# An MoE encoder block, the last microseconds: clock-keeping matmuls, the last weight transfer and the final residual rearranged

**Trace summary.** One profiled execution on the slowest core, in us unless ns is written; L12 is line 12 of the kernel. 1 busy time (PEld: TensorE's weight loads), 2 busy tenths in 40 slices (PEclk: granted clock), 3 DMA queues, 4 the chain that ended last, 5 costly groups with the idle time before them and its releaser, 6 DMA issues.

```text
span 1187.3 us, 17723 instructions
## 1 busy us (share of the span) xinstructions
PE 969.6 (82%) x7026; PEld 399.9 (34%) x7027; DVE 258.8 (22%) x551; ACT 188.7 (16%) x338; POOL 42.6 (4%) x33
## 2 busy tenths in 40 slices
PE   4979998989999676666799996667878799879976
PEld 3564765433333121221233331222222233323322
DVE  1166634411211111111112111111111112212113
ACT  1101524111111111111111111111111111211112
POOL 1070012000000000000000000000000000000000
PEclk8899998899999878879999998879989899999998
DMA  9987675898999999999999999999999993999995
GB/s 349 348 297 286 241 263 193 344 416 342 419 418 418 419 417 418 417 418 418 417 418 418 418 418 418 418 418 418 418 417 418 418 418 124 420 418 418 418 416 206
DMA packets 83955, 448.51 MB, mean 378 GB/s; under 512 B 4340, under 2 KB 6460, under 8 KB 51068
## 3 DMA queue, kind: packets, MB, share of 16 engines
q1 hardware_dynamic: 82684, 445.77, 92.8%
q0 software_dynamic: 832, 2.39, 0.6%
q10 hardware_dynamic: 416, 0.00, 0.0%
HBM read 447.09 MB, written 1.06 MB: 377 GB/s over the span
## 4 chain that ended last, share of the span: by engine, by line
SPq 44%; PE 35%; DMA 11%; DVE 4%; issue 4%; ACT 1%; DVEq 0%; ACTq 0%
SPq L294 43%; DMA mem<-in_w_gu_dram 9%; PE ps L791 8%; PE ps L769 4%; PE ps L813 4%; PE ps L503 2%; PE ps L604 2%; PE ps L809 2%; PE ps L446 2%; DMA cst<-in_consts_dram 1%; PE ps L521 1%; PE ps L456 1%; PE ps L495 1%; PE ps L737 1%; PE ps L632 1%
## 5 line engine op out<-in xcount | busy, mean ns | idle before, releaser
L769 PE MATMUL ps<-mem 128*32 128x512 f32 x1472 | 214.4, 724 | 99.1 <-DMA mem<-in_w_gu_dram 99.1
L791 PE MATMUL ps<-mem 128*64 128x512 f32 x896 | 201.0, 602 | 23.5 <-DMA mem<-in_w_gu_dram 23.5
L769 PEld LDWEIGHTS ps<-mem 128*32 128x32 f32 x1472 | 45.6, 122 | 246.9 <-DMA mem<-in_w_gu_dram 155.6
L791 PEld LDWEIGHTS ps<-mem 128*64 128x64 f32 x896 | 64.8, 138 | 152.6 <-issue 112.5
L1295 DVE TENSOR_SCALAR mem<-ps 64x512 f32<-64x512 f32 x23 | 15.7, 683 | 454.1 <-PE ps L769 454.1
L1007 ACT ACTIVATE mem<-mem 128x512 f32<-128x512 f32 x37 | 23.3, 630 | 510.1 <-DVE mem L1295 314.2
L813 PE MATMUL ps<-mem 128*64 128x512 f32 x448 | 99.2, 595 | 4.3 <-DVE mem L1309 4.3
L809 PE MATMUL ps<-mem 128*32 128x512 f32 x736 | 85.9, 597 | 19.2 <-DMA mem<-in_w_down_dram 10.0
L737 PE MATMUL ps<-mem 64*128 64x512 f32 x296 | 76.3, 635 | 0.0
L1300 DVE TENSOR_SCALAR mem<-ps 128x512 f32<-128x512 f32 x14 | 9.7, 692 | 283.9 <-PE ps L791 283.9
L681 PE MATMUL ps<-mem 128*128 128x64 bf16 x1824 | 66.5, 194 | 0.0
(11 more groups left out here) (208 smaller groups left out, 681.4 us busy)
## 6 DMA issues: line engine op xcount, KB each, us to landing
mem<-in_w_gu_dram SPq DMA_DIRECT2D x128, 2048.0 KB, 25.6
mem<-in_w_down_dram SPq DMA_DIRECT2D x64, 2048.0 KB, 30.6
mem<-in_w_ada_dram SPq DMA_DIRECT2D x11, 2048.0 KB, 12.5
mem<-in_w_in_dram SPq DMA_DIRECT2D x3, 2048.0 KB, 19.1
mem<-in_w_o_dram SPq DMA_DIRECT2D x1, 4096.0 KB, 17.8
mem<-in_w_ada_dram SPq DMA_DIRECT2D x2, 1024.0 KB, 18.8
mem<-rows POOLq DMA_DIRECT2D x4, 512.0 KB, 5.7
mem<-in_w_in_dram SPq DMA_DIRECT2D x1, 1664.0 KB, 20.1
```

What stands on the lines that cost most here:

```text
L769: last = mm(ps[FEW * g:FEW * g + FEW, GATE, :], xgT[:, kk * SLOT:kk * SLOT + FEW], weights(m, u)[:, k, 512 * g:512 * g + 512], start=False ...
L791: last = mm(ps[SLOT * g:SLOT * g + SLOT, GATE + bank, :], xgT[:, kk * SLOT:(kk + 1) * SLOT], weights(m, u)[:, k, bank * F + 512 * g:bank * ...
```

**Timings so far.**

- time, median of 3 runs: 1189.17 us (1188.56 to 1189.89)
- profiled execution: time, span of the core: 1189.33 us, 1187.3 us
- TensorE busy: 969.6 us (82%)
- VectorE / ScalarE / GpSimd busy: 258.8 / 188.7 / 42.6 us
- HBM traffic: 448.51 MB, mean 378 GB/s, 418 GB/s in most slices of the experts' stage
- clock-keeping matmuls after the last expert, combine's first: 1175.32 us, 1176.37 us
- first output store issued: 1182.95 us

**Task.**

```python
h = _rmsnorm(x, g_pre_ffn[l]) * (1 + sc2[:, None, :]) + sh2[:, None, :]
f = _moe(h, w_router[l], b_router[l], w_gu[l], b_gu[l], w_down[l], b_down[l])
x = x + gt2[:, None, :] * _rmsnorm(f, g_post_ffn[l])

# in _moe, per expert:
gu = xb @ w_gu[eb] + b_gu[eb]
gate = jnp.minimum(gu[:, :D_EXPERT], SWIGLU_LIMIT)
up = jnp.clip(gu[:, D_EXPERT:], -SWIGLU_LIMIT, SWIGLU_LIMIT)
glu = gate * jax.nn.sigmoid(gate * SWIGLU_ALPHA)
return ((up + 1) * glu) @ w_down[eb] + b_down[eb]
```

**Change tried.** For the last expert, clock-keeping matmuls run only before the first of the two down units (one instead of three in all), and the one after the last expert is gone. The last down unit comes in two transfers of 1 MB with a semaphore each, and TensorE waits for the second one only before the third of its four slices. At the end, products and squares are made by bank: VectorE multiplies the far bank by gt2 while ScalarE squares the near one, then they change over; VectorE adds the two sums of squares, ScalarE takes the root. VectorE then takes the reciprocals and, for both halves of the tokens, makes the multiplication by the reciprocal and the residual add in one instruction from SBUF. GpSimd has no part in it.

```diff
--- before.py
+++ after.py
@@ -229,7 +229,7 @@
 
         L = {n: sem("in_" + n) for n in (
             "x", "c", "cst", "bada", "gain", "gcol", "wq", "wkv", "relb", "bgu", "adaA", "adaB", "winA", "winQ", "winK",
-            "winV", "gt1", "wo", "sh2", "sc2", "gt2", "rows", f"bc{GT1}", f"bc{SH2}", f"bc{SC2}", f"bc{GT2}", "wr", "bd")}
+            "winV", "gt1", "wo", "sh2", "sc2", "gt2", "rows", f"bc{GT1}", f"bc{SH2}", f"bc{SC2}", f"bc{GT2}", "wr", "bd", "dn_end")}
         for n in ("adaA", "adaB", "gt1", "sh2", "sc2", "gt2"):
             L[n] = (L[n], sem("in_" + n + "_end"))
         L["adaB"] += (sem("in_adaB_last"),)
@@ -242,7 +242,7 @@
             "lg_ps", "g_exp", "gate_ok", "M_ok", "G_ok", "cnt_ps", "nb_ok", "end_ps", "je_ok", "row_ps", "tab_ok", "pos_ok", "GT_ps",
             "GT_sb", "chain_v", "chain_a", "chain_p",
             "sel_ok", "selG_ok", "gath_ps", "xg_ok", "gate_ps", "glu_ok", "comb_ps", "selT_ps", "selT_sb", "gm_ok", "sig_ok", "act_ok",
-            "actT_ps", "actT_sb", "y_sb", "f_rms", "res_mul", "res_sum", "res_ok", "stored")}
+            "actT_ps", "actT_sb", "y_sb", "f_rms", "sq_near", "sq_far", "u_far", "ssq_ok", "rstd_ok", "res_ok", "stored")}
         arrived = [sem(f"unit_arrived{u}") for u in range(RING)]
         used = [sem(f"unit_used{u}") for u in range(UNITS)]
 
@@ -292,6 +292,12 @@
             else:
                 src = dn_v[bass.ds(e, 1), :, 4 * (u - GU_UNITS):4 * (u - GU_UNITS) + 4, :]
             sp.dma_start(weights(m, u), src.rearrange("a p k n -> p (a k) n")).then_inc(arrived[place(m, u)], 16)
+
+        def load_halves(sp, e, m):
+
+            src = dn_v[e:e + 1, :, KC // 2:, :].rearrange("a p k n -> p (a k) n")
+            sp.dma_start(weights(m, UNITS - 1)[:, 0:2, :], src[:, 0:2, :]).then_inc(arrived[place(m, UNITS - 1)], 16)
+            sp.dma_start(weights(m, UNITS - 1)[:, 2:4, :], src[:, 2:4, :]).then_inc(L["dn_end"], 16)
 
         block = ctx.enter_context(nc.Block())
 
@@ -367,14 +373,17 @@
                     if isinstance(e, int) and e + ahead >= E:
                         break
                     sp.wait_ge(used[u], jobs_done)
-                    load(sp, e + ahead, (m + ahead) % TURN, nu)
+                    if isinstance(e, int) and (e + ahead, nu) == (E - 1, UNITS - 1):
+                        load_halves(sp, E - 1, (m + ahead) % TURN)
+                    else:
+                        load(sp, e + ahead, (m + ahead) % TURN, nu)
 
             with sp.Fori(0, E // TURN) as turn:
                 for m in range(TURN):
                     follow(turn * TURN + m, m)
             follow(E // TURN * TURN, 0)
             for t in range(TH):
-                sp.wait_ge(S["res_sum" if t == 0 else "res_ok"], 1)
+                sp.wait_ge(S["res_ok"], t + 1)
                 sp.dma_start(out_v[:, t, :], out_sb[:, t, :]).then_inc(S["stored"], 16)
             sp.wait_ge(S["stored"], 16 * TH)
 
@@ -432,8 +441,6 @@
                     nc.gpsimd.tensor_tensor(h2[:, t, :], h2[:, t, :], hb[:, t, i, :],
                                             ALU.subtract).then_inc(S["hb_sub"], 1)
 
-            pool.wait_ge(S["res_mul"], 1)
-            nc.gpsimd.tensor_tensor(out_sb[:, 0, :], out_sb[:, 0, :], xs[:, 0, :], ALU.add).then_inc(S["res_sum"], 1)
 
 
         @block.tensor
@@ -798,10 +805,12 @@
             def down(turn, m, few, ends):
 
                 for d in range(2):
-                    if ends:
-                        keep_clock(1 + d, TR)
+                    if ends and d == 0:
+                        keep_clock(1, TR)
                     pe.wait_ge(arrived[place(m, GU_UNITS + d)], arrival(turn, m, GU_UNITS + d))
                     for k in range(4):
+                        if ends and (d, k) == (1, 2):
+                            pe.wait_ge(L["dn_end"], 16)
                         g, j = divmod(4 * d + k, 4)
                         for n in range(2):
                             if few:
@@ -855,7 +864,6 @@
                     expert(turn, m)
             for m in range(E % TURN):
                 expert(E // TURN, m, m == E % TURN - 1)
-            keep_clock(1, TR)
             total = pe.value_load(tab[0:1, T_J + E:T_J + E + 1], min_val=E, max_val=JOBS)
             pe.wait_ge(S["y_sb"], total)
             pe.wait_ge(S["selT_sb"], total)
@@ -1015,9 +1023,13 @@
             a(spare, eps, ACT.Sqrt)
             for t in range(TH):
                 act.wait_ge(S["comb_ps"], t + 1)
-                link(a(ring[:, 0, t * D:(t + 1) * D].rearrange("p (n c) -> p n c", n=2), ps[:, 2 * t:2 * t + 2, :],
-                       ACT.Square, accum_out=ssq[:, t:t + 1]))
-                a(rms[:, t:t + 1], ssq[:, t:t + 1], ACT.Sqrt, bias=eps, scale=1.0 / D).then_inc(S["f_rms"], 1)
+                a(ring[:, 0, 2 * t * 512:(2 * t + 1) * 512], ps[:, 2 * t, :], ACT.Square,
+                  accum_out=ssq[:, 2 * t:2 * t + 1]).then_inc(S["sq_near"], 1)
+                act.wait_ge(S["u_far"], t + 1)
+                a(ring[:, 0, (2 * t + 1) * 512:(2 * t + 2) * 512], ps[:, 2 * t + 1, :], ACT.Square,
+                  accum_out=ssq[:, 2 * t + 1:2 * t + 2]).then_inc(S["sq_far"], 1)
+                act.wait_ge(S["ssq_ok"], t + 1)
+                a(rms[:, t:t + 1], ssq[:, 4 + t:5 + t], ACT.Sqrt, bias=eps, scale=1.0 / D).then_inc(S["f_rms"], 1)
 
 
         @block.vector
@@ -1311,16 +1323,20 @@
 
 
             for t in range(TH):
+                dve.wait_ge(S["comb_ps"], t + 1)
+                v.tensor_tensor(out_sb[:, t, 512:D], ps[:, 2 * t + 1, :], bc[GT2][:, 512:D], ALU.mult).then_inc(
+                    S["u_far"], 1)
+                dve.wait_ge(S["sq_near"], t + 1)
+                link(v.tensor_tensor(out_sb[:, t, 0:512], ps[:, 2 * t, :], bc[GT2][:, 0:512], ALU.mult))
+                dve.wait_ge(S["sq_far"], t + 1)
+                v.tensor_tensor(ssq[:, 4 + t:5 + t], ssq[:, 2 * t:2 * t + 1], ssq[:, 2 * t + 1:2 * t + 2],
+                                ALU.add).then_inc(S["ssq_ok"], 1)
+            for t in range(TH):
                 dve.wait_ge(S["f_rms"], t + 1)
-                link(v.reciprocal(rstd[:, t:t + 1], rms[:, t:t + 1]))
-                last = v.scalar_tensor_tensor(out_sb[:, t, :].rearrange("p (n c) -> p n c", n=2),
-                                              ps[:, 2 * t:2 * t + 2, :], rstd[:, t:t + 1],
-                                              bc[GT2].rearrange("p (n c) -> p n c", n=2), ALU.mult, ALU.mult)
-                if t == 0:
-                    last.then_inc(S["res_mul"], 1)
-                else:
-                    link(last)
-                    v.tensor_tensor(out_sb[:, t, :], out_sb[:, t, :], xs[:, t, :], ALU.add).then_inc(S["res_ok"], 1)
+                v.reciprocal(rstd[:, t:t + 1], rms[:, t:t + 1]).then_inc(S["rstd_ok"], 1)
+                dve.wait_ge(S["rstd_ok"], t + 1)
+                v.scalar_tensor_tensor(out_sb[:, t, :], out_sb[:, t, :], rstd[:, t:t + 1], xs[:, t, :],
+                                       ALU.mult, ALU.add).then_inc(S["res_ok"], 1)
 
 
 _INS = ['x', 'c', 'w_ada', 'b_ada', 'g_pre_mix', 'g_post_mix', 'g_pre_ffn', 'g_post_ffn', 'w_in', 'g_q', 'w_qb',
```

**Estimate beforehand.** The prediction saw waits for HBM weights over the last experts, but the change acting afterwards, on a TensorE, ScalarE, VectorE and store chain. Product 1.9 plus tail 0.1 gave 2.0 us (0.17%) saved: 1187.2 us, range 1186.2 to 1188.2.

**Outcome.** The edit hardly moved the run time (-0.23%).

| | before | changed |
|---|---|---|
| time, median of 22 runs each | 1189.53 us (1187.02 to 1195.32) | 1187.78 us (1184.87 to 1190.04) |
| ratio, 95% interval | | 0.9977 (0.9968 to 0.9986) |
| profiled execution: time, span | 1189.33, 1187.3 us | 1190.04, 1188.2 us |
| first matmul on the last gate-and-up unit | 1161.65 us | 1165.17 us |
| from there to the end of the span | 25.65 us | 23.03 us |

The ratio is worth 2.7 us (1.7 to 3.8). The two medians are 1.75 us apart, near the low end of that interval, and the runs of either kernel scatter by over 5 us.

A forecast was written before the change was run, and what follows sets the result against it.

The forecast's parts named there:

- The weights have landed near 1170.1 us, so two transfers buy nothing: Last down unit: remaining 0.44 MB at 418 GB/s gone about 1.05 us into the stretch from 1169 us; split gains nothing.
- The product starts 1.9 us sooner: Last down product: without the clock-keeping matmuls from 1171.55 us (1.98 us, partly overlapped), its second half starts about 1.9 us sooner.
- The tail gives 0.1 us: From the last copy's end to VectorE's last result: about 7.9 us instead of 7.97, counted as 0.1 us gained.
- Up to the second root: New tail, from the copy's end: 1.5 us to the first square, then squares, products and sum; second root starts near 4.9.
- the multiply-adds: End of the tail: two reciprocals of 0.16 us and two multiply-adds of 1.28 us from SBUF, all in sequence.
- the filling matmul ahead of the combine: Before the combine: removal allows a start some 0.3 us earlier, but ScalarE's first square still waits for its table load.
- Without GpSimd beside it the last add loses its 2.08 us: VectorE's last add: its 2.08 us go, but four half-row passes and longer handshakes eat this.
- The way to slower, a falling clock: Without filling matmuls, product and combine at half speed: 1.9 + 2.0 us lost against 2.0 gained, about 1191.1 us; slower 0.06.

**Why the prediction was right about the direction and the range, and wrong about the split transfer and the tail.**

The prediction was 1187.2 us, 2.0 us or 0.17% faster, with a range of 1186.2 to 1188.2. Measured were 1187.78 us and a ratio of 0.9977 (0.9968 to 0.9986), some 2.7 us less. The time lies in the range, and the outcome counts as "same", to which the largest chance (0.61) was given; the gain was still larger than forecast, and its interval lies clear of a ratio of 1. Part of the agreement is luck: 1.9 us were put on the removal of the filling matmuls and nothing on the split transfer, and the runs show 1.64 for the removal without the split and 2.05 with it.

**The main cause.** The gain comes from the two filling matmuls (four in the trace, 1.98 us) that stood between the two halves of the last down product. The weights that they were meant to bridge to landed 0.2 us after they began (1171.76 against 1171.55 us), and they held TensorE until 1173.46 us, on the chain that ends the kernel. With them put back alone into the changed kernel, the stretch from the first matmul on the last gate-and-up unit to the copy of the last result went from 11.75 us back to 13.80, exactly that of before, and the ratio to before was 0.9995. With them gone but the last unit in one transfer, it was 12.16. So their removal is worth 13.80 - 12.16 = 1.64 us by itself and 2.05 with the split transfer, and the split is worth nothing while they stand. The whole, counted from that first matmul to the end, came down by 2.62 us:

| part | us | shown by |
|---|---|---|
| filling matmuls between the down products gone | 1.64 | 13.80 before, 12.16 with one transfer |
| last down unit in two transfers, once they are gone | 0.41 | 12.16 with one transfer, 11.75 |
| combine starts 0.28 us sooner, no filling matmul ahead | 0.11 | 7.97 before, 7.86 with the old tail behind the new start |
| new residual tail to VectorE's last result | 0.25 | 7.86 with the old tail, 7.61 |
| from VectorE's last result to the end (the stores) | 0.21 | 3.29 before and 3.32 with the old tail, 3.08 |

The third and fourth rows depend on the order in which they are taken: with the filling matmul put back ahead of the new tail the stretch was 7.78 us, so that the new tail is worth 0.19 by itself (7.97 - 7.78) and the earlier combine 0.17 behind it.

**"The weights have landed near 1170.1 us, so two transfers buy nothing": wrong.** This step let 0.44 MB flow at the mean rate of 418 GB/s. It misread an average: the last bytes go over few engines, slowly. Each engine adds one to the unit's semaphore when its share is there; in the trace twelve of the sixteen have done so by 1170.38 us, and the last four follow from 1171.66 to 1171.76. The three units before it have the same late end, so from one landing to the next the rate does hold: 4.19 MB at 418 GB/s are 10.0 us, and the last unit landed 10.2 behind the last gate-and-up unit (1161.6 to 1171.8). By half microseconds the kernel before shows

```profile
1169.50:1170.00 0.50, 0.50 (x5) 0.16 (x8) 0.00 (x0) 0.00 (x0) 0.00 (x0) 1.00 0.67 246
1170.00:1170.50 0.50, 0.50 (x8) 0.13 (x4) 0.00 (x0) 0.00 (x0) 0.00 (x0) 1.00 0.24 98
1170.50:1171.00 0.50, 0.50 (x8) 0.13 (x4) 0.00 (x0) 0.00 (x0) 0.00 (x0) 1.00 0.24 98
1171.00:1171.50 0.50, 0.50 (x8) 0.00 (x0) 0.00 (x0) 0.00 (x0) 0.00 (x0) 1.00 0.12 49
1171.50:1172.00 0.50, 0.50 (x5) 0.30 (x2) 0.00 (x0) 0.00 (x0) 0.00 (x0) 1.00 0.00 0
```

where the last two numbers are the DMA share and GB/s, and the issue of that unit, with what the view of its line adds, is

```profile
L294 SPq DMA_DIRECT2D mem<-in_w_down_dram x1: 12090/12090/12090, 1136.8 to 1136.8; - x1
...
DMA to landing us min/median/max: 35.0/35.0/35.0
```

1136.81 + 35.0 = 1171.8 us: the unit lands 1.7 us later than the prediction put it, 10.16 us behind the first matmul on the last gate-and-up unit, while TensorE could have begun on it at about 9.76. With one transfer the product started at 10.17, as that landing has it. With two, the first half is long there, and the second half, issued at 1152.46 us and landed 22.8 us later, at 1175.3, is some 0.1 us ahead of the weight load that needs it (1175.38). In the trace that load still names the DMA as what released it, but its 0.30 us of idle time is that of the loads beside it, so nothing is lost there. The Trainium skill, "DMA: Bandwidth & Descriptors", section "Why a DMA increments its semaphore by 16 and not by 1", says that a transfer runs on up to 16 engines that finish independently and that only the full count means that all data has landed. The trace agrees: a share of 0.24, some four engines, from 1170 to 1171 us, and four increments 1.3 us behind the other twelve.

Where the four engines lost that time can be read in the trace too. In the kernel before, the sixteen increments lie within 0.37 us for the unit landed at 1125.2 us. Then the DMA engines also fetch instructions, of which there were none from 276 to 1129 us; the queues from 1125 us to the end are

```profile
q1 hardware_dynamic: 3727, 19.65, 74.1%
q8 instruction: 5, 0.08, 0.5%
```

Each of the five is one packet of 16 KB that takes 1.0 to 1.1 us. The first four begin at 1129.2, 1135.3, 1143.4 and 1150.2 us, and the engines that finish over a microsecond after the first are one for the unit landed at 1131.5 us, two for that at 1141.7, three at 1146.7 and four at 1156.6. The same steps stand in all six profiled kernels. So the late end is probably the instruction fetches' doing, one engine for each; no run left them out.

**"The product starts 1.9 us sooner": right in kind, 2.05 in size.** It took the spacing of the starts before (1171.55 to 1173.46, 1.91 us). The first product's start is 8.04 us behind the first matmul on the last gate-and-up unit in both kernels; before, the filling matmuls followed 1.86 us later (1169.69 to 1171.55), in the changed kernel the second product follows 1.72 later (9.76 - 8.04), and that seam is the other 0.14. As seen, 0.41 of the 2.05 needed the split that the prediction had counted as nothing.

**"The tail gives 0.1 us": too little.** It gave 0.57 us from the copy's start to the end, 11.85 to 11.28. Up to the second root the sum was right: 4.9 us was forecast, 1182.37 - 1177.51 = 4.86 measured. Three terms were missed. First, the multiply-adds were put one behind the other with their reciprocals, in 3.0 us; VectorE needs only its own add of the two sums before the first reciprocal, and the second reciprocal overlaps the first multiply-add (it starts at 1183.64, before that one ends at 1183.72), so from the second root's start 2.75 us were enough. Second, the filling matmul ahead of the combine was taken to be hidden by ScalarE's table load. With it put back into the changed kernel, the tail was 0.17 us longer: there VectorE's product and ScalarE's square both start 1.18 us behind the combine's start, so the combine holds them; without it they start 1.17 and 1.36 behind, and only the square still waits for the table load. The next square waits for that product, and comes 1.98 us behind the copy's end instead of 2.23. The table load hides a part of the filling matmul, not all. Third, the stores were left out of the sum. Before, they were issued some 1.1 us apart, and the stretches show the DMA engines full without a break until the end; now they are 1.4 apart, and the share dips between them:

```profile
1185.25:1185.75 0.50, 0.00 (x0) 0.00 (x0) 0.00 (x0) 0.00 (x0) 0.00 (x0) 0.50 1.03 418
1185.75:1186.25 0.50, 0.00 (x0) 0.00 (x0) 0.00 (x0) 0.00 (x0) 0.00 (x0) 0.50 0.78 295
1186.25:1186.75 0.50, 0.00 (x0) 0.00 (x0) 0.00 (x0) 0.00 (x0) 0.00 (x0) 0.50 1.02 418
```

The second store lands 2.7 us after its issue instead of 2.9. That queueing makes this 0.2 us is an inference from these rows; no run changed the spacing alone.

**"Without GpSimd beside it the last add loses its 2.08 us": right.** The same addition of 128x1024 floats took 1.22 us on VectorE in the attention stage of the kernel before, twice, the first time with GpSimd at rest:

```profile
L1193 DVE TENSOR_TENSOR xs<-xs,mem 128x1024 f32<-128x1024 f32 x2 | 2.4, 1224 | 0.1
```

At the end it took 2.08 us beside GpSimd's addition, before and again with the old tail put back. GpSimd's runs from 1180.58 to 1182.92, VectorE's from 1181.93 to 1184.01, 1.09 us after GpSimd's end. That looks like waiting and then running. The Trainium skill, "SBUF — State Buffer", section "Who interferes with whom", says so: an instruction of VectorE with two inputs in SBUF contends with one of GpSimd that reads SBUF, and the one that is not first blocks. By that rule it would end, as an estimate, near 1182.92 + 1.22 = 1184.14; the trace has 1184.01. The new form still has two inputs in SBUF, takes 1.28 us alone and does more.

**The way to slower, a falling clock, did not come.** This was the forecast's strongest way to a slower kernel. The granted clock was 1.00 in the combine after 0.70 us of idle TensorE, and its eight matmuls took 1.99 us with and without the filling matmul. The clock does fall in this stage elsewhere: after 3.04 us of idleness before 1155.24 us in the changed kernel, the stretch shows 0.55, and 16 matmuls took 3.42 us instead of 1.92:

```profile
1155.00:1158.70 3.70, 3.46 (x17) 0.70 (x17) 0.00 (x0) 0.00 (x0) 0.00 (x0) 0.55 1.00 418
```

```profile
1155.24 3.42 PE L776 MATMUL ps<-mem 128*32 128x512 f32 x16 [3.04 <-DMA mem<-in_w_gu_dram]
```

It was off the end's path there, since the next unit had yet to land. The length of a wait does not settle it alone: one unit earlier TensorE waited 1.69 us in the kernel before and its 16 matmuls took 3.37 us at a granted clock of 0.57, while in the changed kernel the same 16 took 1.92 us behind a wait of 1.65. So a full clock after 0.70 us is what these traces show, and no bound on how long a wait may be. The filling matmuls ahead of the last gate-and-up units, which were kept, stand in waits for weights; the two between the down products stood where TensorE had work on both sides.

**Why the profiled spans say the opposite.** The profiled execution of the changed kernel is 0.9 us longer in span. Its queue issued a group of four gate-and-up transfers in 24.5 us, the kernel before in 21.1, about 200 us into the run, long before the changed code:

```profile
201.45 24.53 SPq L294 DMA_DIRECT2D mem<-in_w_gu_dram  x4
227.26 2.09 SPq L294 DMA_DIRECT2D mem<-in_w_down_dram  x2
```

Among six profiled kernels this stretch took 21.0 to 21.1 us in three and 24.5 to 24.6 in three, with nothing between; the last gate-and-up unit was reached at 1161.7 to 1162.2 us in the first three and at 1165.2 to 1167.1 in the others. It is one source of a scatter that is larger than the whole gain. The length doesn't follow the code: the changed kernel has the long one, and with a single clock-keeping matmul put back ahead of the combine it had the short one. Why it has two lengths stays open; no run was made for it. Most of the later start of the last stage comes from there: the changed kernel's transfers are issued 3.0 us later than before at 227 us, and 3.4 us later at 1120 us.

**What to carry to other kernels.**

A matmul that only keeps the clock belongs in a wait that is long enough for the clock to fall, and where the data comes before it ends it costs the rest of its length: measure the landing behind it, not the wait that it was written for. For the last transfer in a stream, don't work out the landing from the bytes left at the mean rate; read issue plus time to landing, or count on from the landing before it, and split it so that the first matmuls need only what came first. When an effect is smaller than the scatter of runs, count from an event just ahead of the changed code: here that gave 2.62 us from one pair of traces, where spans had the wrong sign.

**What the runs showed of the hardware.**

- The last 2 MB of a stream at 418 GB/s ended unevenly: a microsecond with a DMA share of 0.24, then 0.12 or 0.08, so that the landing came 1.7 us later than the bytes left at the mean rate would have it.
- That unevenness was not there in mid-run: the sixteen increments of a unit's semaphore lay within 0.37 us at 1125 us in the kernel before, and within 1.8 us from 1131.5 us on. Four instruction fetches of 16 KB, 1.0 to 1.1 us each, fall into the stretch from 1129 to 1151 us, and one engine more is over a microsecond late behind each of them, to the end of the stream; all six profiled kernels show it.
- TensorE's granted clock stayed at 1.00 (the level of 2.4 GHz) through 0.70 us of idleness behind a busy stretch, and was 0.55 on the mean, near the level of 1.2 GHz, behind 3.04 us of idleness that followed 16 matmuls of 1.92 us in all. Behind a wait of 1.69 us it was 0.57 in the kernel before, and behind one of 1.65 us at the same place in the changed kernel the matmuls ran at their full-clock length.
- In the down products the weight loads run about one group of four matmuls (0.43 us) ahead of the matmuls: where the weights came 0.82 us later than the first possible load (10.17 us from the anchor, the first matmul on the last gate-and-up unit, against 9.35), the product started only 0.41 us later.
